# PEER retrieval: the last two token blocks through all experts, the projections in fewer half-heads, U and V rows requested in turn

### What is the reference?

```python
def peer(x, wq, sub_keys, u_tab, v_tab):          # x: 1024 tokens x 1024
    q = (xt @ wq).reshape(t, 8, 2, 128)
    scores = jnp.einsum('thpd,hpnd->thpn', q, sub_keys)      # 128 keys per half
    s1, i1 = lax.top_k(scores[:, :, 0], 16)
    s2, i2 = lax.top_k(scores[:, :, 1], 16)
    cand_s = s1[..., :, None] + s2[..., None, :]
    cand_i = i1[..., :, None] * 128 + i2[..., None, :]
    top_s, pos = lax.top_k(cand_s, 16)
    idx = take_along_axis(cand_i, pos)                       # of 16384 experts
    gate = jax.nn.softmax(top_s)
    h = jnp.einsum('thkd,td->thk', u_tab[idx], xt)           # 8 heads x 16 experts
    return jnp.einsum('thk,thkd->td', jax.nn.gelu(h) * gate, v_tab[idx])

# per layer: proj = x @ w_in; y = gates * (RG-LRU branch, chunked gMLP branch)
x = layer_norm(ALPHA * x + y @ w_out, ln1_g, ln1_b)
x = layer_norm(ALPHA * x + peer(x, ...), ln2_g, ln2_b)
```

### What does the change do?

- Only blocks 0 to 5 are gathered: 96 half-heads in place of 128. The 256 tokens of blocks 6 and 7 go through all 16384 experts in 128 tiles of 128 experts. A tile takes 8 matmuls for U (128x128 with 128x256), a gelu over 128x256, a product with the dense gates, and 4 matmuls for V (128x128 with 128x512). The host also passes U transposed (`u_t`).
- The dense gates are made on the chip: 16 selections (`pick`) in half-heads 51 to 65, then 32 steps (`spread`) in half-heads 67 to 72 that turn them by one-hot products, 8 tokens at a time, into a 256 x 16384 table, which is written to HBM in 8 pieces and read back in groups of four tiles.
- The tiles are spread over half-heads 73 to 95. From half-head 72 on VectorE combines all V rows itself; in half-heads 18 to 47 (but the first two of a block) it combines 2 of 8.
- The second half's a2 takes 3 half-heads per channel tile in place of 4, a3 begins at half-head 41, a4 at 48 with 3 steps in 2 half-heads.
- ScalarE writes the diagonals; GpSimd requests U row s, then V row s of the half-head before, in turn.

```diff
+NGB = 6
+NG = NGB * HEADS
+NH = 2 * NG
+A2_AT, A2_SPAN = 2 * HEADS, 3
+A3_AT = A2_AT + A2_SPAN * CT + 1
+A4_AT = A3_AT + 7
+PICKS = {51: (0,), 53: (1,), 55: (2,), 57: (3,), 59: (4,), 60: (5, 6), 61: (7, 8), 62: (9, 10),
+         63: (11, 12), 64: (13, 14), 65: (15,)}
+SPREADS = {67: range(0, 6), 68: range(6, 12), 69: range(12, 18), 70: range(18, 24), 71: range(24, 29),
+           72: range(29, 32)}
+DENSE_AT = 73
+def by_vector(H):
+    if H >= 72:
+        return RING
+    return 2 if 18 <= H < 48 and H % 16 >= 2 else 0
+def tiles_at(H):
+    n = NH - DENSE_AT
+    return range(NKEY * (H - DENSE_AT) // n, NKEY * (H - DENSE_AT + 1) // n) if H >= DENSE_AT else range(0)
...
 # SyncE
+            for i in range(NKEY):
+                eng.dma_start(du[i % 4][:, :, :].rearrange("p k n -> p (k n)"), u_t[i]).then_inc(du_in[i % 4], 16)
+                if i % 4 == 0:
+                    eng.dma_start(dgt[i // 4 % 2].rearrange("p k a t -> p k (a t)"),
+                                  g_d[:, :, i:i + 4, :].rearrange("k p a t -> p k (a t)")
+                                  ).then_inc(dgt_in[i // 4 % 2], 16)
+                eng.dma_start(dv[i % 4][:, :], peer_v[i * P:(i + 1) * P, :]).then_inc(dv_in[i % 4], 16)
...
 # GpSimd
+            for H in range(NH):
+                for s in range(RING):
+                    gather_u(H, s)
+                    if H:
+                        gather_v(H - 1, s)
...
 # ScalarE
+            def diagonals(H):
+                for s in range(by_vector(H), RING):
+                    eng.activation(diag[:, s, :], ident[:, :], ACT.Copy, scale=wact[:, H % 2, s:s + 1]
+                                   ).then_inc(diag_ready, 1)
+            def spread_right(q):
+                for k in range(SPREAD):
+                    eng.activation(right[q % 2][:, k, :], count[:, :], ACT.Square, scale=-1.0,
+                                   bias=by_pick[:, blk, 1, t + k:t + k + 1])
+                eng.activation(right[q % 2][:, :, :], right[q % 2][:, :, :], ACT.Relu, scale=-1.0, bias=ones[:, :]
+                               ).then_inc(right_ready, 1)
+            def tile_gelu(i):
+                eng.activation(dg[i % 4][:, :], ps[:, TILE_BANKS[i % 4], 0:DT],
+                               ACT.Gelu_apprx_tanh).then_inc(dg_ready, 1)
...
 # TensorE
+            def dense_u(i):
+                for k in range(KT):
+                    mm = eng.matmul(ps[:, TILE_BANKS[i % 4], 0:DT], du[i % 4][:, k, :],
+                                    x1t[:, k, HALF - DT:], start=(k == 0), stop=(k == KT - 1))
+            def dense_v(i):
+                for blk in range(DB):
+                    for j in range(2):
+                        mm = eng.matmul(ps[:, 2 + 2 * blk + j, :], da[i % 4][:, blk * P:(blk + 1) * P],
+                                        dv[i % 4][:, j * HALF:(j + 1) * HALF],
+                                        start=False, stop=False, skip_group_check=True)
...
 # VectorE
+            def tile_gates(i):
+                eng.tensor_tensor(by_stage(da[i % 4]), by_stage(dg[i % 4][:, :]), dgt[i // 4 % 2][:, :, i % 4, :],
+                                  ALU.mult).then_inc(da_ready, 1)
+            def combine(H, s):
+                eng.scalar_tensor_tensor(out=acc[:, :], in0=v_ring[s], scalar=w, in1=acc[:, :],
+                                         op0=ALU.mult, op1=ALU.add).then_inc(combined, 1)
```

More of the change, by code:

```diff
@@ L58 @@
 QT = 2 * HEADS
-NG = NBLK * HEADS
+NGB = 6
+NG = NGB * HEADS
+NH = 2 * NG
+DB = NBLK - NGB
+DT = DB * P
+NPICK = DB * HEADS
 RING = 8
-LEAD = 1
 CONV = 4
@@ L144, in build @@
         first_knock = s_b[:, 0:P]
[L145 to L148, removed]
+        top_v = sb("top_v", [P, NPAIR, 2, TOPK])
+        top_i = sb("top_i", [P, NPAIR, 2, TOPK], U16)
+        ids = sb("ids", [P, 2, TOPK], U16)
+        gates = sb("gates", [P, 2, TOPK])
         id_now = sb("id_now", [P, 2, TOPK], U32)
@@ L370, in gather_v @@
[L370 to L395, removed]
+            def gather_u(H, s):
+                if H:
+                    wait_alone(eng, u_used, RING * (H - 1) + s + 1)
+                k = (H % 2) * RING + s
+                eng.indirect_dma_start(u_ring[s], None, peer_u, bass.IndirectOffsetOnAxis(
+                    ap=id_now[:, H // 2 % 2, k:k + 1], axis=0)).then_inc(u_in[s], 16)
@@ new lines, in gather_v @@
+            def gather_v(H, s):
+                if H and s < by_vector(H - 1):
+                    wait_alone(eng, combined, VECTOR_BEFORE[H - 1] + s + 1)
+                elif H:
+                    wait_alone(eng, v_used, by_tensor_through(H - 1, s))
+                k = (H % 2) * RING + s
+                eng.indirect_dma_start(v_ring[s], None, peer_v, bass.IndirectOffsetOnAxis(
+                    ap=id_now[:, H // 2 % 2, k:k + 1], axis=0)).then_inc(v_in[s], 16)
+            eng.wait_ge(o_mm, 2 * BPH)
@@ L595, in _ @@
             load_next(1)
[L598 to L668, removed]
@@ L669, in _, with phase @@
-            evacuate(NBLK - 1)
-            final_std(NBLK - 1)
-            store(NBLK - 1)
+            def phase(H):
+                for t in A4_FIRST_MM[H] if H < len(A4_FIRST_MM) else ():
+                    a4(0, t)
+                if A1_FROM <= H < A2_AT:
+                    a1(1, H - A1_FROM)
+                if H == A2_AT:
+                    eng.wait_ge(sc_ev, 2 + QT)
+                if A2_AT <= H <= A2_AT + A2_SPAN * CT:
+                    c, step = divmod(H - A2_AT, A2_SPAN)
+                    if step == 0 and c:
+                        a2_step(1, c - 1, 3)
+                    if c < CT:
+                        a2_step(1, c, step)
+                if A3_AT <= H < A4_AT:
+                    a3(1, H - A3_AT)
+                for t in A4_LATER.get(H, ()):
+                    a4(1, t)
+                if H == PICKED:
+                    eng.wait_ge(picked_all, 1)
+                    eng.activation(dgate[:, :, :], dgate[:, :, :], ACT.Exp).then_inc(pick_exp, 1)
+                if H == PICKED + 1:
+                    for blk in range(DB):
+                        eng.wait_ge(pick_t, blk + 1)
+                        eng.activation(by_pick[:, blk, :, :], ps[:, 2 + blk, 0:3 * P].rearrange(
+                            "p (j t) -> p j t", j=3), ACT.Copy).then_inc(pick_ev, 1)
+                    eng.drain()
+                for q in SPREADS.get(H, ()):
+                    spread_right(q)
+                    if q:
+                        spread_out(q - 1)
+                    if q == NSPREAD - 1:
+                        spread_out(q)
@@ new lines, in _ @@
+            for H in range(NH):
+                b, p = divmod(H, 2 * HEADS)
+                tiles = tiles_at(H)
+                for i in tiles[:len(TILE_SLOTS)]:
+                    tile_gelu(i)
+                gelu(H)
+                if H:
+                    diagonals(H - 1)
+                if p == 0 and 0 < b <= 4:
+                    evacuate(b - 1)
+                    if b + 1 < BPH:
+                        load_next(b + 1)
+                phase(H)
+                for i in tiles[len(TILE_SLOTS):]:
+                    tile_gelu(i)
+                if H % 2 == 0 and H // 2 + 1 < NG:
+                    softmax_exp(H // 2 + 1)
+                if b and p == 6:
+                    final_std(b - 1)
+                if b and p == 8:
+                    store(b - 1, res)
+                if H == DENSE_AT - 1:
+                    evacuate(4)
@@ L674, in _ @@
+            final_std(NGB - 1)
+            store(NGB - 1, acc)
+            for k in range(DB):
+                dense_std(k)
+            eng.wait_ge(stored, 16 * NGB)
         @block.tensor
         def _(eng):
-            eng.sem_inc(v_used, RING)
             eng.sem_inc(mix_mm, 1)
@@ new lines, in seed, with by_pick_transposed @@
+                mm.then_inc(seeded, 1)
+            def combine(H, s):
+                eng.wait_ge(diag_ready, by_tensor_through(H, s))
+                eng.wait_ge(v_in[s], 16 * (H + 1))
+                for j in range(2):
+                    mm = eng.matmul(ps[:, j, :], diag[:, s, :], v_ring[s][:, j * HALF:(j + 1) * HALF],
+                                    start=False, stop=False, skip_group_check=True)
+                mm.then_inc(v_used, 1)
+            def by_pick_transposed():
+                eng.wait_ge(sc_ev, 2 * QT + 2)
+                eng.wait_ge(pick_gate, 1)
+                for blk in range(DB):
+                    for j in range(3):
+                        mm = eng.transpose(ps[:, 2 + blk, j * P:(j + 1) * P],
+                                           picks[:, blk, j, :] if j < 2 else dgate[:, blk, :], ident[:, :])
+                    mm.then_inc(pick_t, 1)
@@ new lines, in spread @@
+            def spread(q):
+                if q == 0:
+                    eng.wait_ge(pick_ev, DB)
+                if q >= 3:
+                    eng.wait_ge(spread_ev, q - 2)
+                eng.wait_ge(left_ready, q + 1)
+                eng.wait_ge(right_ready, q + 1)
```

(194 more changed lines are left out.)

342 lines of the change are left out of this document (217 added, 125 removed).

### What does the profiler show before the change?

One profiled execution on the slowest core, in us unless ns is written; L12 is line 12 of the kernel. 1 busy time (PEld: TensorE's weight loads), 2 busy tenths in 40 slices (PEclk: granted clock), 3 DMA queues, 4 the chain that ended last, 5 costly groups with the idle time before them and its releaser, 6 DMA issues.

```text
span 3360.6 us, 34011 instructions
## 1 busy us (share of the span) xinstructions
PE 2932.9 (87%) x7424; PEld 1424.7 (42%) x7424; DVE 2398.5 (71%) x5988; ACT 588.5 (18%) x797; POOL 2222.9 (66%) x2120
## 2 busy tenths in 40 slices
PE   8999799998999999998979899877777777777777
PEld 7887444443444444443434444332333333333233
DVE  5555688867677767776777888867766766776764
ACT  4764101101222221111010111001110111111110
POOL 0000467777777777777677777777777777777775
PEclk9999899999999999999989999988988888888888
DMA  5223699999999999999999999999999999999997
GB/s 193 90 84 124 241 334 391 386 385 351 367 392 390 395 365 380 394 384 394 330 411 393 399 382 400 368 375 389 396 394 381 398 389 380 399 393 383 379 385 296
DMA packets 323022, 1181.25 MB, mean 351 GB/s; under 512 B 35840, under 2 KB 35840, under 8 KB 322944
## 3 DMA queue, kind: packets, MB, share of 16 engines
q0 software_dynamic: 294912, 1073.87, 83.2%
q1 hardware_dynamic: 25872, 98.62, 7.8%
q10 hardware_dynamic: 2160, 7.87, 0.6%
HBM read 1171.82 MB, written 8.39 MB: 351 GB/s over the span
## 4 chain that ended last, share of the span: by engine, by line
PE 62%; DMA 11%; DVE 9%; issue 7%; POOL 6%; DVEq 3%; ACT 1%; POOLq 0%; ACTq 0%; SPq 0%
PE ps L888 37%; PE ps L682 12%; DMA u_area<-peer_u_dram,id_now 11%; PE ps L691 6%; DVE u_area L1273 4%; POOL u_area L363 4%; PE ps L785 3%; DVEq L1279 2%; POOL v_rows L363 2%; PE ps L706 1%; DVE diag L1286 1%; PE ps L751 1%; PE ps L824 0%; PE ps L823 0%; PE ps L866 0%
## 5 line engine op out<-in xcount | busy, mean ns | idle before, releaser
L888 PE MATMUL ps<-v_rows,diag 128*128 128x512 f32 x4096 | 1926.6, 631 | 378.6 <-DVE diag L1286 378.5
L1273 DVE CUSTOM_DVE_ANT_0 u_area<-u_area,x_now 128x1024 f32<-128x1024 f32 x1024 | 1234.5, 1225 | 441.5 <-DMA u_area<-peer_u_dram,id_now 413.6
L888 PEld LDWEIGHTS ps<-v_rows,diag 128*128 128x128 f32 x4096 | 823.4, 203 | 1457.3 <-issue 1064.2
L363 POOL DMA_INDIRECT v_rows<-peer_v_dram,id_now x1024 | 1140.6, 1114 | 387.4 <-issue 275.6
L363 POOL DMA_INDIRECT u_area<-peer_u_dram,id_now x1024 | 1065.0, 1040 | 356.9 <-issue 256.4
L546 ACT ACT_TABLE_LOAD x98 | 125.7, 1283 | 1159.9 <-DVE hdot L1273 1147.3
L682 PE MATMUL ps<-x_area,w_area 128*128 128x512 f32 x640 | 279.9, 592 | 0.0
L1286 DVE TENSOR_SCALAR diag<-ident,wact 128x128 f32<-128x128 f32 x1024 | 220.9, 308 | 36.4 <-PE ps L888 20.3
L376 POOL CAST id_now<-ids 128x16 uint32 (+1 forms) x64 | 15.4, 241 | 349.1 <-DVE ids L1254 348.9
L682 PE MATMUL ps<-v_area,w_area 128*128 128x512 f32 (+1 forms) x512 | 221.4, 585 | 0.0
L682 PEld LDWEIGHTS ps<-x_area,w_area 128*128 128x128 f32 x640 | 121.0, 190 | 149.2 <-issue 149.2
(11 more groups left out here) (165 smaller groups left out, 1895.5 us busy)
## 6 DMA issues: line engine op xcount, KB each, us to landing
w_area<-w_mix_dram SPq DMA_DIRECT2D x64, 512.0 KB, 6.6
w_area<-w_q_dram SPq DMA_DIRECT2D x32, 576.0 KB, 7.1
u_area<-peer_u_dram,id_now POOLq DMA_INDIRECT x1024, 6.6
v_rows<-peer_v_dram,id_now POOLq DMA_INDIRECT x1024, 6.5
w_area<-w_gb_dram SPq DMA_DIRECT2D x16, 640.0 KB, 5.7
w_area<-w_v_dram SPq DMA_DIRECT2D x16, 512.0 KB, 8.8
w_area<-w_out_dram SPq DMA_DIRECT2D x16, 512.0 KB, 8.2
ln_gb<-ln_dram SPq DMA_DIRECT2D x10, 512.0 KB, 12.5
```

Source lines behind the costliest of these rows:

```text
L363: eng.indirect_dma_start(ring[s], None, table, bass.IndirectOffsetOnAxis(ap=id_now[:, par, c * RING + s:c * RING + s + 1], axis=0)).then_i ...
L888: mm = eng.matmul(ps[:, j, :], diag[:, s, :], v_ring[s][:, j * HALF:(j + 1) * HALF], start=False, stop=False, skip_group_check=True)
L1273: eng.tensor_tensor_reduce(u_ring[s], u_ring[s], x1_now[:, :], 1.0, 0.0, ALU.mult, ALU.add, hdot[:, c, s:s + 1]).then_inc(u_used, 1)
```

### How fast was the old version?

| | before |
|---|---|
| time, median of 3 runs | 3354.55 us (3352.9 to 3363.01) |
| span of the profiled execution | 3360.6 us |
| TensorE matmul busy | 2932.9 us, 87% |
| VectorE busy | 2398.5 us, 71% |
| GpSimd busy | 2222.9 us, 66% |
| ScalarE busy | 588.5 us, 18% |
| moved by DMA | 1181.25 MB, of it 1073.87 MB by the gathers |

### What was expected?

It took gathers to bound the kernel where the change acts, and TensorE and transfers to be full together in the dense stretch. Half-head 73 near 2240, plus 965 and 25, gave 3230 us, 3110 to 3345 in 8 of 10 cases.

### Faster or slower?

Run time went up by 20.2%.

The changed kernel took 4044.07 us (median of 4 runs, 4034.83 to 4048.72) against 3358.78 us of the kernel before in the same comparison: ratio 1.2021, 95% interval 1.1984 to 1.2057. It is 20% slower.

A forecast was written before the change was run, and what follows sets the result against it.

The forecast's parts named there:

- requesting U and V rows in turn changes nothing where the transfers are full: GpSimd's gather requests: alternating U and V rows was put at no effect where transfers are full.
- Half-head 60 near 1890 us: Before the dense stretch: projections' matmuls only move to earlier half-heads, so half-head 60 comes near 1890 us.
- The 25 us of a half-head with two picks: Half-heads with two selections each: VectorE is brought to about 25 us a half-head.
- The one-hot steps, 33 us a half-head: Half-heads 67 to 72: a chain through VectorE, ScalarE and TensorE makes them about 33 us each.
- A dense tile of 7.0 us: Dense stretch, TensorE: 8 x 0.44 + 4 x 0.88 = 7.0 us a tile, 900 us for 128 tiles.
- 965 + 25 us from half-head 73 to the end: From about 2240 us: 965 us for the dense stretch, 25 us for the last normalisations and stores.
- both are full together: Dense stretch: TensorE's 900 us of tiles and the transfers' 885 us at 389 GB/s fill both at once.
- The way to the other side: Tiles' loads wait behind gathers in full DMA engines with four buffers: 8.5 us a tile, 3400 us; slower overall 0.15.
- The 40 us that it named for a half-head with one-hot steps: Part of the slower case with full DMA engines: one-hot steps take 40 us a half-head.

### Why was the prediction wrong?

Forecast were 3230 us, faster with a chance of 0.80, for a change that took 4044 us against 3359 us.

**Main cause of the measured outcome: GpSimd's requests in turn.** One step of the prediction said that requesting U and V rows in turn changes nothing where the transfers are full. That step failed and carries three quarters of the miss: the order costs 612 us of the changed kernel's 4044. With the 8 U rows requested ahead of the 8 V rows and nothing else different, the changed kernel took 3431.5 us in place of 4044.1; with the alternating order put into the kernel before and nothing else, that took 4413.8 us in place of 3355.3. The transfers were full because of the order, not whatever the order. GpSimd requests in program order, and a request that waits for its slot holds back all that stand behind it. V row 0 waits until TensorE has used the first diagonal of the half-head before, and VectorE makes the weights for that only behind the dots of the half-head that follows. In blocks, 8 U requests are out before that wait and fill it. In turn, 7 of the 8 U rows stand behind it, though their slots are free, and the dots of the next half-head, which the next diagonals need, can't end until they have landed: a closed circle of 5.3 us (last dot's end to V row 0), 18.7 us (to the last U request), 5.2 us (until its dot) and 1.3 us (the dot), 30.5 us in all, where full transfers need 21.6. A second order has a part in closing it, VectorE's weights behind the next dots; it was never changed in a run. The Trainium skill, "DMA: Bandwidth & Descriptors", section "Anatomy of one DMA", says that a wait on a semaphore takes place on the issuing sequencer before dispatch and that the DMA engines only consume their queues; the traces agree, with GpSimd idle for 9.56 us ahead of V row 0 and the DMA share at 0.73 to 0.77.

**What the order was mixed up with.** Under the alternating order ScalarE writing the diagonals costs nothing in sum: with VectorE writing them again the time was 4043.0 us. VectorE combining 2 of 8 V rows costs 96 us under that order (3948.4 us without), because slot 0 then waits for VectorE's work beside the gathers as well; with U rows requested first the half-heads in which it does so took 25.3 us each, against 24.8 in the kernel before.

**Half-head 60 near 1890 us.** The prediction had the projections only move to earlier half-heads, at no price for how they are packed there. The dots of half-head 60 were done at 2450 us, and at 1976 us with U rows requested first. The rest is the packing of a4 (queries, scores, best keys): two steps in one half-head make VectorE wait for scores behind 8 combines. With one step in each half-head, and the picks spread as well, half-head 60 came at 1886 us, half-heads 48 to 66 took 459 us in place of 532, and the kernel 55 us less. The 25 us of a half-head with two picks came out near, at 24.0 us with U rows first.

**The one-hot steps, 33 us a half-head.** A chain through VectorE, ScalarE and TensorE was the right mechanism: with U rows first, between 2140 and 2395 us, ScalarE was busy for 196 of 255 us, VectorE waited 57 us for TensorE and TensorE 46 us for ScalarE. The size was short. From the dots of half-head 66 to those of 72 it took 214 us, 35.6 each, but the one-hot steps stand behind the dots of their half-head, and from the dots of 67 to those of 73, where all of them lie, it took 254 us, 42.4 each.

**A dense tile of 7.0 us, and 965 + 25 us from half-head 73 to the end.** The work was right, 6.88 us a tile with TensorE never idle, but only when SyncE asks for the U tiles three tiles ahead. As the change has it, from the dots of half-head 72 to the end took 1146 us (1096 with U rows first), since the U tile is requested one tile before its use, behind the V tile's wait, and lands after 7.8 us where a tile takes 6.9. With that order mended too it took 938 us, the last one-hot steps included, and the kernel 3273.0 us, 2.8% faster than the kernel before. The prediction took "both are full together" from a sum; of these runs it is true of that one alone (DMA share 1.02, TensorE 400 of 400 us).

**The way to the other side.** Named was that the tiles' loads wait behind the gathers in full DMA engines, 8.5 us a tile and 3400 us. The 8.5 us came (1132 records in 400 us are 47.2 tiles, 8.48 us each), but not from full engines: their share was 0.84, and asking earlier sufficed to fill them. The 40 us that it named for a half-head with one-hot steps came too, 42.4 us with U rows first, and not from full engines either, as their share there was 0.85. So the nearness of the 3431.5 us of that run to 3400 us is luck.

The miss of 814 us is thus 612 us for the order of GpSimd's requests, 158 us for the order of SyncE's, and 55 us for the packing of a4, which add to 825 us; the last two were measured with the first mended, each alone and on another chip. That the three bring it near 3230 us is in part luck: by the same marks half-heads 67 to 72 took 16 us more than forecast (214 against 198), and the stretch behind half-head 72 took 52 us less (938 against 990).

### What carries over to other kernels?

Where one engine requests the rows of two rings, put first the requests whose slots are already free, and those that wait for the end of the current step last: ask of every wait in an issuing queue what stands behind it and who needs that (here 612 us of 4044). A full DMA share in the profile before proves that its order of requests suffices, not that any order does. A ring of four is worth what the issuing queue lets be used of it, so look from the request to the use and compare that with the time to landing.

### What did the runs show of the hardware?

- Transfers requested by GpSimd and SyncE shared the DMA engines without loss: with gathers, 512 KB tiles and the gate table in short pieces together, the core moved 393 GB/s at a share of 1.02, where gathers alone moved 389 GB/s. A single transfer took longer to land: gathers 9.9 and 11.1 us (median) in place of 6.1 and 6.2, the gate pieces 17.4 and 17.7 us.
- Where TensorE was busy for 84.83 of 160 us its granted clock was 0.74; in a stretch where it was busy for all of 400 us it was 1.00. Within one turn it was 0.50 (1.2 GHz) after a pause of 13.85 us and 1.00 (2.4 GHz) again from 2517 us on, 6 us after the first product.
- With TensorE never waiting, a dense tile's 16 records of 256 columns and 8 of 512 took 6.88 us. Records of 512 columns began 0.43 us apart, which leaves 0.215 us for one of 256, half of it (an estimate: 6.88 less 8 x 0.43, by 16). The busy times by line (419.5 us for 1856 records of 256 columns, 0.226 us each) add to 838.6 us in a stretch of 800 us and so are some per cent too long.
